# Gated projections of three layers as seven block products instead of eight

## The chip, the cores and the metric

The kernel runs on one core of a Trainium2 chip. One launch computes three transformer blocks one after the other. The metric is the time of one execution on the device in microseconds; the median of three runs is 3114.38 us (3113.82 to 3119.32).

## The reference, cut to what matters

All three blocks end in a feed-forward layer on 512 tokens with 1024 features and 2816 hidden features. In three of the four layers the hidden features have no convolution in front, and it is these three that change:

```python
h2 = rms_norm(x, g_ffn[layer])                  # 512 x 1024
gate = jnp.einsum('bsd,df->bsf', h2, w_gate[layer])   # 1024 x 2816
up = jnp.einsum('bsd,df->bsf', h2, w_up[layer])       # 1024 x 2816
x = x + jnp.einsum('bsf,fd->bsd', jax.nn.silu(gate) * up, w_down[layer])
```

Two of them are the two layers of the second block, the third is the one layer of the third block (there gate and up are the two halves of one matrix `w_ffn_in`). The feed-forward layer of the first block has a convolution and keeps its code.

## The kernel before, in words

Data lie transposed: features on the 128 partitions, the T = 512 tokens along the free axis. An array of 1024 features is KD = 8 tiles of 128 x 512. Products are made to float32 accuracy out of three matmuls: each operand is split into a rounded part (`hi`, in the matmul's own format) and the rest (`lo`), and TensorE adds hi*hi, lo*hi and hi*lo in PSUM (`three_passes`, lines 229 to 231).

The hidden features of a gated layer are cut into FF_CHUNKS = 11 chunks of 256 columns. A weight chunk is a unit of 2048 words for each partition, 1 MB, and there are two of them for each chunk, gate and up. A unit goes through a ring with two slots: SyncE issues its load (`Units.load`), ScalarE rounds it to `w_hi` (`Units.round`, line 294), VectorE makes the rest `w_lo` (`Units.rest`, line 300), TensorE uses it and frees the slot.

`Gated.multiply` runs, for each chunk, gate and up, two 128-column tiles each, eight feature tiles, three passes: 2 x 2 x 8 x 3 = 96 matmuls of 512 columns into four PSUM banks; even chunks use banks 0 to 3, odd ones 4 to 7. `Gated.finish` (VectorE) then multiplies the banks in place by the tokens' norm factor `stat` (line 784), and makes `hidden = silu(gate) * up` (line 794), where ScalarE made the silu out of the bank (`Gated.activate`, line 767). Every engine runs its own program in the order in which it is written, and they meet at semaphores. `Gated.round` and `Gated.rest` write ScalarE's and VectorE's order: split the units of the next chunk, then finish this one.

Around the gated stage in `dense_chain` and `chain_into_states` stand `Rows` (the output projection ahead of it and the down projection behind it, with `FIRST` as the order of the banks at the start) and `Norm`. At the seam from `Rows` to `Gated`, `Norm.residuals` on VectorE adds each bank to the residual (line 622) and makes the rests `h_lo` of the normed activations (line 631, `rest`); TensorE's first gated chunk waits for each of these rests, then for the sum of squares (line 665, `sum_squares`) before `total_up`. GpSimd (POOL in the profile) does nothing in these stages.

## Time and profile before

| | |
|---|---|
| median of three runs | 3114.38 us |
| span of the profiled execution, first to last instruction | 3109.0 us |
| around the span, to the median | 5.4 us |
| TensorE matmul busy | 97% of the span |
| VectorE busy | 55% |
| ScalarE busy | 40% |
| GpSimd busy | 9% |

The busy time of an engine is the time in which one of its instructions stood in the record. The profile was taken on one execution; a row of it names the line of the kernel, the engine, the operation, what it wrote and read, the shapes and a duration. Where an instruction waits for something that is no semaphore, its record is longer, since the wait is inside.

The gated stages of the three layers that change run from 989.5 to 1229.7, from 1670.5 to 1910.7 and from 2723.1 to 2963.3 us of the span.

### The profile page before, as it was taken

To read this page: it belongs to the slowest core of one execution; us is meant where nothing else is said; L and a number is where in the kernel's file an instruction comes from. 1 tells how busy PE (TensorE), PEld (TensorE's weight loads), DVE (VectorE), ACT (ScalarE), POOL (GpSimd) and SP (SyncE) were. 2 spreads that over 40 slices of the span, in tenths; PEclk is the share of its full clock that TensorE was granted. 3 is DMA by queue.
4 is the path that set the end of the run, shared out by engine and by line. 5 is a ranking of instruction groups with operands and counts; after the bars stand their busy time and mean duration, and the time that the engine had idled before them with its cause. 6 is when DMAs were issued, how large, how long until landed. Compare 5 with 4: busy or idle time off the path is not lost. (4 is left out here: it accounts for less than half of the span.)

```text
span 3109.0 us, 38750 instructions
## 1 busy us (share of the span) xinstructions
PE 3011.2 (97%) x14886; PEld 2507.5 (81%) x14886; DVE 1709.2 (55%) x2567; ACT 1231.3 (40%) x1740; POOL 290.6 (9%) x270
## 2 busy tenths in 40 slices
PE   8999999999989999999989999999999999999998
PEld 6788888888778888888878888888767888788887
DVE  4465766457775434359675334376646665453432
ACT  3454433334474222243563222246544644232222
POOL 0010000007300000009100000000200122200000
PEclk9989999999999999999999999999999999999998
DMA  4312222222113322222123332223244442422221
GB/s 161 96 42 69 95 93 96 95 97 82 43 49 106 98 94 95 95 84 95 26 68 97 100 102 96 95 83 131 86 136 156 132 146 85 176 98 96 95 95 54
DMA packets 186056, 298.04 MB, mean 96 GB/s; under 512 B 12173, under 2 KB 112224, under 8 KB 185273
## 3 DMA queue, kind: packets, MB, share of 16 engines
q1 hardware_dynamic: 185913, 296.11, 29.0%
q8 instruction: 92, 1.51, 0.2%
q14 instruction: 51, 0.42, 0.0%
HBM read 272.87 MB, written 14.80 MB: 93 GB/s over the span
## 5 line engine op out<-in xcount | busy, mean ns | idle before, releaser
L300 DVE TENSOR_TENSOR w_lo<-ring,w_hi 128x2048 fp32r<-128x2048 f32 (+2 forms) x224 | 511.4, 2283 | 590.9 <-ACT w_hi L294 590.8
L229 PE MATMUL psum<-h_hi,w_hi 128*128 128x512 f32 x1888 | 742.1, 393 | 2.6 <-SPq L102 1.9
L231 PE MATMUL psum<-h_hi,w_lo 128*128 128x512 f32 x1888 | 735.0, 389 | 0.0
L230 PE MATMUL psum<-h_lo,w_hi 128*128 128x512 f32 x1888 | 734.8, 389 | 0.0
L294 ACT ACTIVATE w_hi<-ring 128x2048 fp32r<-128x2048 f32 (+2 forms) x224 | 423.4, 1890 | 651.4 <-PE psum L231 626.7
L229 PEld LDWEIGHTS psum<-h_hi,w_hi 128*128 128x128 f32 x1888 | 354.5, 188 | 84.9 <-issue 10.1
L230 PEld LDWEIGHTS psum<-h_lo,w_hi 128*128 128x128 f32 x1888 | 354.5, 188 | 74.7 <-issue 2.4
L231 PEld LDWEIGHTS psum<-h_hi,w_lo 128*128 128x128 f32 x1888 | 354.4, 188 | 74.6
L229 PE MATMUL psum<-s_hi,w_hi 128*128 128x512 f32 x1024 | 403.4, 394 | 7.1 <-DVE w_lo L300 1.8
L231 PE MATMUL psum<-s_hi,w_lo 128*128 128x512 f32 x1024 | 401.5, 392 | 0.0
L230 PE MATMUL psum<-s_lo,w_hi 128*128 128x512 f32 x1024 | 398.6, 389 | 0.0
L229 PE MATMUL psum<-w_hi,h_hi 128*128 128x512 f32 (+2 forms) x736 | 286.3, 389 | 3.7 <-DVE residual L2501 2.7
L231 PE MATMUL psum<-w_hi,h_lo 128*128 128x512 f32 (+2 forms) x736 | 278.9, 379 | 0.0
L230 PE MATMUL psum<-w_lo,h_hi 128*128 128x512 f32 (+2 forms) x736 | 278.6, 378 | 0.0
L407 DVE TENSOR_TENSOR s_lo<-work,s_hi 128x1024 fp32r<-128x1024 f32 x63 | 77.9, 1236 | 325.5 <-ACT s_hi L401 325.4
L229 PEld LDWEIGHTS psum<-s_hi,w_hi 128*128 128x128 f32 x1024 | 192.4, 188 | 49.4 <-DVE w_lo L300 3.4
L231 PEld LDWEIGHTS psum<-s_hi,w_lo 128*128 128x128 f32 x1024 | 192.3, 188 | 43.8
L230 PEld LDWEIGHTS psum<-s_lo,w_hi 128*128 128x128 f32 x1024 | 192.3, 188 | 42.5
L401 ACT ACTIVATE s_hi<-work 128x1024 fp32r (+1 forms) x63 | 66.7, 1059 | 395.9 <-PE psum L231 382.9
L229 PEld LDWEIGHTS psum<-w_hi,h_hi 128*128 128x128 f32 x736 | 139.1, 189 | 30.2 <-ACT residual L2467 2.9
L231 PEld LDWEIGHTS psum<-w_hi,h_lo 128*128 128x128 f32 x736 | 138.9, 189 | 26.1
L230 PEld LDWEIGHTS psum<-w_lo,h_hi 128*128 128x128 f32 x736 | 139.1, 189 | 25.8 <-issue 2.4
(473 smaller groups left out, 3541.6 us busy)
## 6 DMA issues: line engine op xcount, KB each, us to landing
ring<-in_w_in SPq DMA_DIRECT2D x66, 1024.0 KB, 5.1
ring<-in_w_up SPq DMA_DIRECT2D x44, 1024.0 KB, 5.2
...
```

The lines of the kernel that those rows point to most:

```text
L229: nc.tensor.matmul(bank, l_hi, r_hi, start=start, stop=False)
L230: nc.tensor.matmul(bank, l_hi, r_lo, start=False, stop=False)
L231: return nc.tensor.matmul(bank, l_lo, r_hi, start=False, stop=stop)
L294: self.core.nc.scalar.activation(hi, self.core.raw(s, a)[:, :, 0:n], ACT.Copy).then_inc(r.rounded[s], 1)
L300: self.core.nc.vector.tensor_tensor(lo, self.core.raw(s, a)[:, :, 0:n], hi.bitcast(F32), ALU.subtract).then_inc(r.split[s], 1)
L401: self.core.nc.scalar.activation(self.core.s_hi[:, s, :, :], self.src[:, bass.ds(4 * c + 2 * half, 2), :], ACT.Copy).then_inc(self.source_ ...
L407: return self.core.nc.vector.tensor_tensor(self.core.s_lo[:, s, :, :], self.src[:, bass.ds(4 * c + 2 * half, 2), :], self.core.s_hi[:, s, ...
```

## The change

The class `Seven` takes the place of `Gated` in the three layers. Chunks 0 and 1 keep the old form. For chunks 2 to 10 the two weight units are cut into four blocks of 512 features x 256 columns (b11 and b21 are the upper and lower feature half of gate, b12 and b22 those of up), and the activations into four blocks of 512 features x 256 tokens. Seven block products (j = 0 to 6), each of 2 x 4 x 3 = 24 matmuls of 256 columns, replace 96 matmuls of 512 columns, so a chunk has 168.

The sums of blocks that this takes are made by GpSimd. `Seven.on_pool`: once in a layer the normed activations (two instructions of 128x2048) and four sums of them, s1 to s4 (128x1024 each). `combine`, for each chunk: t3, the new b12, t2 and the new b21, 128x1024 each; t3 of the next chunk waits until VectorE has made the rest of block 4 of this chunk, b21 until it has made that of block 1 of its own chunk. `cross`, for each chunk: an addition and a multiplication of 128x512.

ScalarE rounds seven blocks of 128x1024 (`round_block`) instead of two units of 128x2048, and copies four partial results out of PSUM (`keep`). VectorE makes seven rests (`rest_block`), and adds, scales and multiplies the partial results (`add_gate`, `scale_gate`, `add_up`, `scale_up`, `make_low` for the first 256 tokens, `scale_high` and `make_high` for the other 256). Blocks are rounded three products ahead. `gate_low` exists once, so `keep` of product 0 waits for `make_low` of the chunk before; TensorE's product 2 writes the bank that this `keep` reads, and product 6 the one of `keep` of product 4.

```diff
 class Rows:
     SEMS = ("source_rounded",)
     FIRST = (4, 5, 6, 7, 0, 1, 2, 3)
+    BEHIND_SEVEN = (4, 5, 6, 7, 3, 0, 1, 2)
...
 class Gated:
     SEMS = ("scaled", "silus", "made", "biased", "convolved", "conv_steps")
     STARTS = {"made": CT + 1}
+    PLAIN = FF_CHUNKS
...
-        self.units = ring.take((FF_CHUNKS,) * 2, (CT * FF_CHUNKS,) * 2)
+        self.units = ring.take((self.PLAIN,) * 2, (CT * self.PLAIN,) * 2)
...
-        walk(sp, FF_CHUNKS, visit)
+        walk(sp, self.PLAIN, visit)
...
+class Seven(Gated):
+    PLAIN = 2
...
+    PRODUCTS = 7
+    BLOCK = UNIT // 2
+    HALF_T = T // 2
+    HALF_K = KD // 2
+    HIDDEN_SIDES = 6
...
+        self.b11 = ring_at(gate_raw, K, H)
+        self.b12 = work(13312, K, H), ring_at(gate_raw + self.BLOCK, K, H)
+        self.b21 = work(20480, K, H), ring_at(up_raw, K, H)
+        self.b22 = work(21504, K, H), ring_at(up_raw + self.BLOCK, K, H)
+        self.t3, self.t2 = work(22528, K, H), work(23552, K, H)
...
+        self.gate_low, self.up_low, self.gate_high, self.up_high = (work(KF * T + n * T, 2, H) for n in range(4))
...
+    def raw_of(self, n):
+        q, j, p = self.of(n)
+        return (self.b11, self.b21[p], self.t2, self.b12[p], self.t3, self.b22[p], self.b21[p])[j]
+    def moving(self, j, k):
+        K, H, h = self.HALF_K, self.HALF_T, (self.core.h_hi, self.core.h_lo)
+        first, second, last = ([v[:, a + k, lo:lo + H] for v in h] for a, lo in ((0, 0), (K, 0), (K, H)))
+        pick = lambda s: [v[:, k, :] for v in s]
+        return (first, second, pick(self.s2_split), pick(self.s1_split), pick(self.s3_split), pick(self.s4_split), last)[j]
+    def bank_of(self, n):
+        q, j, p = self.of(n)
+        gate, up, both = self.banks(q)
+        return (both, gate, both, up, both, up, both)[j]
+    def on_pool(self, pool):
+        g, K, H, norm = self.core.nc.gpsimd, self.HALF_K, self.HALF_T, self.norm
+        for n in range(2):
+            pool.wait_ge(norm.residual, K * (n + 1))
+            ks = slice(K * n, K * (n + 1))
+            g.tensor_tensor(self.h[:, ks, :], self.core.x[:, ks, :], norm.gain[:, ks].unsqueeze(2).broadcast_to([P, K, T]),
+                            ALU.mult).then_inc(self.gained, 1)
+        pool.wait_ge(self.gained, 2)
+        h11, h21 = self.h[:, 0:K, 0:H], self.h[:, 0:K, H:T]
+        h12, h22 = self.h[:, K:KD, 0:H], self.h[:, K:KD, H:T]
+        g.tensor_tensor(self.s1, h21, h22, ALU.add).then_inc(self.sums, 1)
+        pool.wait_ge(self.sums, 1)
+        g.tensor_tensor(self.s2, self.s1, h11, ALU.subtract).then_inc(self.sums, 1)
+        pool.wait_ge(self.sums, 2)
+        g.tensor_tensor(self.s4, h12, self.s2, ALU.subtract).then_inc(self.sums, 1)
+        g.tensor_tensor(self.s3, h11, h21, ALU.subtract).then_inc(self.sums, 1)
+        for q in range(self.chunks):
+            self.combine(pool, q)
+            if q:
+                self.cross(pool, q - 1)
+        self.cross(pool, self.chunks - 1)
+    def combine(self, pool, q):
+        g, p = self.core.nc.gpsimd, (q + self.PLAIN) % 2
+        n, loaded = self.PRODUCTS * q, 16 * (q // 2 + 1)
+        pool.wait_ge(self.in_22[p], loaded)
+        pool.wait_ge(self.in_12[p], loaded)
+        if q:
+            pool.wait_ge(self.split, n - self.PRODUCTS + 4 + 1)
+        g.tensor_tensor(self.t3, self.b22[p], self.b12[p], ALU.subtract).then_inc(self.combined, 1)
+        pool.wait_ge(self.in_11, 16 * (q + 1))
+        pool.wait_ge(self.combined, 4 * q + 1)
+        g.tensor_tensor(self.b12[p], self.b12[p], self.b11, ALU.subtract).then_inc(self.combined, 1)
+        g.tensor_tensor(self.t2, self.t3, self.b11, ALU.add).then_inc(self.combined, 1)
+        pool.wait_ge(self.split, n + 1 + 1)
+        pool.wait_ge(self.combined, 4 * q + 3)
+        g.tensor_tensor(self.b21[p], self.b21[p], self.t2, ALU.subtract).then_inc(self.combined, 1)
+    def cross(self, pool, q):
+        g = self.core.nc.gpsimd
+        pool.wait_ge(self.kept, 4 * q + 4)
+        g.tensor_tensor(self.up_high, self.up_high, self.gate_high, ALU.add).then_inc(self.crossed, 1)
+        pool.wait_ge(self.crossed, 2 * q + 1)
+        g.tensor_tensor(self.up_high, self.up_high, self.stat_half(1), ALU.mult).then_inc(self.crossed, 1)
+    def product(self, pe, n):
+        core, K, H = self.core, self.HALF_K, self.HALF_T
+        q, j, _ = self.of(n)
+        self.wait_bank_free(pe, q, j)
+        if q == 0 and 2 <= j <= 5:
+            pe.wait_ge(self.sum_split, (1, 2, 4, 3)[j - 2])
+        before = {2: 1, 4: 2, 5: 3, 6: 4}
+        if j in before:
+            pe.wait_ge(self.kept, 4 * q + before[j])
+        pe.wait_ge(self.split, n + 1)
+        slot = self.weight_slot(n)
+        for m in range(2):
+            for k in range(K):
+                at = slot % 2 * self.BLOCK + k * CHUNK_COLS + m * P
+                weight = [w[:, slot // 2, at:at + P] for w in (core.w_hi, core.w_lo)]
+                bank, (l_hi, l_lo), (r_hi, r_lo) = self.bank_of(n)[:, m * H:(m + 1) * H], weight, self.moving(j, k)
+                for i, (left, right) in enumerate(((l_hi, r_hi), (l_hi, r_lo), (l_lo, r_hi))):
+                    mm = core.nc.tensor.matmul(bank, left, right, start=(j in (0, 1, 3) and m + k + i == 0),
+                                               stop=(k == K - 1 and i == 2), skip_group_check=True)
+        mm.then_inc(self.multiplied, 1)
+    def round_block(self, act, n):
+        q, j, p = self.of(n)
+        if n < 4:
+            self.units.wait_used(act, n // 2, CT * self.PLAIN)
+        else:
+            act.wait_ge(self.multiplied, self.slot_before(n) + 1)
+        if j == 0:
+            act.wait_ge(self.in_11, 16 * (q + 1))
+        elif j in (1, 5):
+            act.wait_ge((self.in_21 if j == 1 else self.in_22)[p], 16 * (q // 2 + 1))
+        else:
+            act.wait_ge(self.combined, 4 * q + {4: 1, 3: 2, 2: 3, 6: 4}[j])
+        self.core.nc.scalar.activation(self.slot_view(self.core.w_hi, n), self.raw_of(n), ACT.Copy).then_inc(self.rounded, 1)
+    def rest_block(self, dve, n):
+        dve.wait_ge(self.rounded, n + 1)
+        hi, lo = self.slot_view(self.core.w_hi, n), self.slot_view(self.core.w_lo, n)
+        self.core.nc.vector.tensor_tensor(lo, self.raw_of(n), hi.bitcast(F32), ALU.subtract).then_inc(self.split, 1)
+    def keep(self, act, n):
+        q, j, _ = self.of(n)
+        to = {0: self.gate_low, 2: self.up_low, 3: self.gate_high, 4: self.up_high}.get(j)
+        if to is None:
+            return
+        act.wait_ge(self.multiplied, n + 1)
+        if j == 0:
+            act.wait_ge(self.made, CT + 1 + CT * (q + self.PLAIN - 1) + 1)
+        if j == 3:
+            act.wait_ge(self.made, CT + 1 + CT * (q + self.PLAIN))
+        self.core.nc.scalar.activation(to, self.tiles(self.bank_of(n)), ACT.Copy).then_inc(self.kept, 1)
+    def silu_low(self, act, q):
+        act.wait_ge(self.low_steps, 4 * q + 2)
+        self.core.nc.scalar.activation(self.gate_low, self.gate_low, ACT.Silu).then_inc(self.low_silus, 1)
+    def silu_high(self, act, q):
+        act.wait_ge(self.high_scaled, q + 1)
+        act.wait_ge(self.crossed, 2 * q + 1)
+        self.core.nc.scalar.activation(self.gate_high, self.tiles(self.banks(q)[2]), ACT.Silu).then_inc(self.high_silus, 1)
+    def add_gate(self, dve, q):
+        dve.wait_ge(self.kept, 4 * q + 1)
+        dve.wait_ge(self.multiplied, self.PRODUCTS * q + 2)
+        self.core.nc.vector.tensor_tensor(self.gate_low, self.gate_low, self.tiles(self.banks(q)[0]), ALU.add
+                                          ).then_inc(self.low_steps, 1)
+    def scale_gate(self, dve, q):
+        dve.wait_ge(self.low_steps, 4 * q + 1)
+        self.core.nc.vector.tensor_tensor(self.gate_low, self.gate_low, self.stat_half(0), ALU.mult).then_inc(self.low_steps, 1)
+    def add_up(self, dve, q):
+        dve.wait_ge(self.kept, 4 * q + 2)
+        dve.wait_ge(self.multiplied, self.PRODUCTS * q + 6)
+        self.core.nc.vector.tensor_tensor(self.up_low, self.up_low, self.tiles(self.banks(q)[1]), ALU.add
+                                          ).then_inc(self.low_steps, 1)
+    def scale_up(self, dve, q):
+        dve.wait_ge(self.low_steps, 4 * q + 3)
+        self.core.nc.vector.tensor_tensor(self.up_low, self.up_low, self.stat_half(0), ALU.mult).then_inc(self.low_steps, 1)
+    def make_low(self, dve, q):
+        dve.wait_ge(self.low_silus, q + 1)
+        dve.wait_ge(self.low_steps, 4 * q + 4)
+        self.core.nc.vector.tensor_tensor(self.hidden_half(q, 0), self.gate_low, self.up_low, ALU.mult).then_inc(self.made, 1)
+    def scale_high(self, dve, q):
+        dve.wait_ge(self.multiplied, self.PRODUCTS * (q + 1))
+        both = self.tiles(self.banks(q)[2])
+        self.core.nc.vector.tensor_tensor(both, both, self.stat_half(1), ALU.mult).then_inc(self.high_scaled, 1)
+    def make_high(self, dve, q):
+        dve.wait_ge(self.high_silus, q + 1)
+        dve.wait_ge(self.crossed, 2 * q + 2)
+        self.core.nc.vector.tensor_tensor(self.hidden_half(q, 1), self.gate_high, self.up_high, ALU.mult).then_inc(self.made, 1)
+    def round(self, act, following):
+        units, norm = self.units, self.norm
+        norm.split(act, lambda: units.round(act, 0, 1, CT))
+        norm.squares(act)
+        units.round(act, 1, 0, CT)
+        norm.take_root(act)
+        units.round(act, 1, 1, CT)
+        self.activate(act, 0, 0)
+        for i in range(3):
+            self.round_sum(act, i)
+        self.round_block(act, 0)
+        self.round_block(act, 1)
+        self.activate(act, 1, 1)
+        self.round_block(act, 2)
+        self.round_sum(act, 3)
+        for n in range(self.total):
+            q, j, _ = self.of(n)
+            if n:
+                self.keep(act, n - 1)
+            if n + 3 < self.total:
+                self.round_block(act, n + 3)
+            if j == 1 and q:
+                self.silu_high(act, q - 1)
+            if j == 4:
+                self.silu_low(act, q)
+            if n == self.total - 2:
+                act.wait_ge(self.multiplied, self.total - 2)
+                following.round_first(act)
+        self.silu_high(act, self.chunks - 1)
+        act.wait_ge(self.multiplied, self.total)
+    def rest(self, dve, following):
+        units, norm = self.units, self.norm
+        norm.residuals(dve, lambda: units.rest(dve, 0, 1))
+        norm.sum_squares(dve)
+        units.rest(dve, 1, 0)
+        norm.mean(dve)
+        norm.invert(dve)
+        units.rest(dve, 1, 1)
+        self.finish(dve, 0, 0)
+        for i in range(3):
+            self.rest_sum(dve, i)
+        self.rest_block(dve, 0)
+        self.rest_block(dve, 1)
+        self.finish(dve, 1, 1)
+        self.rest_block(dve, 2)
+        self.rest_sum(dve, 3)
+        for n in range(self.total):
+            q, j, _ = self.of(n)
+            if n + 3 < self.total:
+                self.rest_block(dve, n + 3)
+            if j == 0 and q:
+                self.end_chunk(dve, q - 1)
+            if j == 2:
+                if q:
+                    self.make_high(dve, q - 1)
+                self.add_gate(dve, q)
+            if j == 3:
+                self.scale_gate(dve, q)
+            if j == 6:
+                self.add_up(dve, q)
+            if n == self.total - 2:
+                following.rest_first(dve)
+        self.end_chunk(dve, self.chunks - 1)
+        self.make_high(dve, self.chunks - 1)
+    def end_chunk(self, dve, q):
+        self.scale_high(dve, q)
+        self.scale_up(dve, q)
+        self.make_low(dve, q)
...
+    kind = Gated if conv else Seven
...
-                         paired=conv is not None)
+                         Rows.FIRST if conv else Rows.BEHIND_SEVEN, paired=conv is not None)
...
-            if final:
-                finish.load(sp)
             gated.load(sp)
             rows_down.load(sp)
+            if final:
+                gated.wait_raw_done(sp)
+                finish.load(sp)
...
+            if not conv:
+                gated.on_pool(pool)
...
+        gated = Seven(ring, norm, gate, up, hidden, None, own("gated", Seven.SEMS))
+        rows_down = Rows(ring, hidden, KF, down, own("down", Rows.SEMS), gated.hidden_ready, gated.banks_free,
+                         Rows.BEHIND_SEVEN)
...
-            rider.load_small(sp)
             gated.load(sp)
             rows_down.load(sp)
+            rider.load_small(sp)
...
+            gated.on_pool(pool)
+            gated.wait_raw_done(pool)
             rider.on_pool(pool)```

On VectorE the changed program stands as follows around one chunk. The first piece is the kernel before in the middle layer's last chunks (L300 makes a unit's rest, L784 scales a bank, L794 makes hidden), the second is `Seven` in the same layer (L1090 `rest_block`, L1131 `add_gate`, L1136 `scale_gate`, L1141 `add_up`, L1156 `scale_high`, L1146 `scale_up`, L1151 `make_low`).

```order
L300 TENSOR_TENSOR w_lo<-ring,w_hi 128x2048 x2
L784 TENSOR_TENSOR psum<-psum,work 128x512 x3
L794 TENSOR_TENSOR work<-work,psum 128x512
L784 TENSOR_TENSOR psum<-psum,work 128x512
L794 TENSOR_TENSOR work<-work,psum 128x512
```

```order
L1131 TENSOR_TENSOR work<-work,psum 128x512
L1090 TENSOR_TENSOR w_lo<-work,w_hi 128x1024
L1136 TENSOR_TENSOR work<-work 128x512
L1090 TENSOR_TENSOR w_lo<-ring,w_hi 128x1024 x2
L1090 TENSOR_TENSOR w_lo<-work,w_hi 128x1024
L1141 TENSOR_TENSOR work<-work,psum 128x512
L1090 TENSOR_TENSOR w_lo<-ring,w_hi 128x1024
L1156 TENSOR_TENSOR psum<-psum,work 128x512
L1146 TENSOR_TENSOR work<-work 128x512
L1151 TENSOR_TENSOR work<-work 128x2x256
```

Eight instructions of a chunk became fourteen; the scaling and the last product, which read PSUM, became in part instructions that read two operands in SBUF.

On GpSimd the same layer's program gets the following, where it had nothing (L991 the normed activations, L996 to L1001 the sums, L1015 to L1022 `combine`, L1027 and L1029 `cross`). It is a piece of the difference between the two programs.

```order
+L991 TENSOR_TENSOR work<-residual,constants 128x2048 x2
+L996 TENSOR_TENSOR work<-work 128x1024
+L998 TENSOR_TENSOR work<-work 128x1024
+L1000 TENSOR_TENSOR work<-work 128x1024
+L1001 TENSOR_TENSOR work<-work 128x1024
+L1015 TENSOR_TENSOR work<-work 128x1024
+L1018 TENSOR_TENSOR work<-work,ring 128x1024
+L1019 TENSOR_TENSOR work<-work,ring 128x1024
+L1022 TENSOR_TENSOR work<-work 128x1024
```

The first six of these stand at the seam in which VectorE makes residual and norm, the last four come once for each of the nine chunks.

## Rows read from the trace of the kernel before

**Rows 1.** The page: busy time, share of the span, instructions of each engine.
```profile
PE 3011.2 (97%) x14886; PEld 2507.5 (81%) x14886; DVE 1709.2 (55%) x2567; ACT 1231.3 (40%) x1740; POOL 290.6 (9%) x270
```

**Rows 2.** Two gated stages: length, busy time of PE, PEld, DVE, ACT, POOL, clock.
```profile
989.50:1229.70 240.20, 240.20 (x1059) 198.54 (x1058) 106.64 (x106) 66.55 (x60) 0.00 (x0) 1.00 0.30 96
2723.10:2963.30 240.20, 240.20 (x1060) 198.50 (x1059) 106.67 (x106) 65.26 (x59) 0.00 (x0) 1.00 0.29 96
```

**Rows 3.** Longest waits of the first gated stage: us in total, times, longest.
```profile
ACT w_hi L294 <- PE psum L231: 126.3, 19, 9.0
DVE w_lo L300 <- ACT w_hi L294: 121.5, 21, 8.6
```

**Rows 4.** Timeline around 720 us, PE, then its weight loads: start, us.
```profile
719.96 0.40 PE L1041 MATMUL psum<-indexer_I-3079_3080 96*128 96x256 f32 x2
720.20 0.40 PE L229 MATMUL psum<-w_hi,h_hi 128*128 128x512 f32 x1
...
719.74 0.42 PEld L1041 LDWEIGHTS psum<-indexer_I-3079_3080 96*128 96x128 f32 x2
720.08 0.19 PEld L229 LDWEIGHTS psum<-w_hi,h_hi 128*128 128x128 f32 x1
```

**Rows 5.** Groups by line and shape, first gated stage: busy us, mean ns.
```profile
L784 DVE TENSOR_TENSOR psum<-psum,work 128x512 f32<-128x512 f32 x43 | 27.7, 691 | 0.0
L767 ACT ACTIVATE work<-psum 128x512 f32<-128x512 f32 x22 | 13.0, 598 | 30.3 <-DVE psum L784 27.2 <-issue 3.0
L665 DVE TENSOR_TENSOR work<-work 128x512 f32<-128x512 f32 x7 | 4.8, 692 | 0.6
L407 DVE TENSOR_TENSOR s_lo<-work,s_hi 128x1024 fp32r<-128x1024 f32 x1 | 1.2, 1225 | 3.7 <-ACT s_hi L401 3.7
L401 ACT ACTIVATE s_hi<-work 128x1024 fp32r<-128x1024 f32 x1 | 1.1, 1061 | 4.8 <-PE psum L231 4.8
```

**Rows 6.** Groups by line and shape, whole span, GpSimd.
```profile
L1460 POOL TENSOR_TENSOR normed<-normed,ring 128x256 f32<-128x256 f32 x16 | 11.7, 731 | 63.1 <-DVE ring L1510 63.1
L4170 POOL TENSOR_TENSOR work<-work,constants 128x1024 f32<-128x1024 f32 x4 | 7.5, 1898 | 0.0
```

**Rows 7.** Timeline, GpSimd beside VectorE at 2667, 2205 and 2632 us.
```profile
2667.04 2.56 POOL L541 TENSOR_TENSOR work<-work 128x512 f32<-128x512 f32 x2
2668.46 3.28 DVE L300 TENSOR_TENSOR w_lo<-ring,w_hi 128x2048 fp32r<-128x2048 f32 x1 [7.87 <-ACT w_hi L294]
2669.55 3.35 POOL L541 TENSOR_TENSOR work<-work 128x512 f32<-128x512 f32 x1
...
2205.03 1.78 DVE L3399 TENSOR_TENSOR work<-work 128x512 f32<-128x512 f32 x1
2206.22 1.74 POOL L3522 TENSOR_TENSOR work<-work 128x512 f32<-128x512 f32 x1
...
2631.70 1.31 POOL L4333 TENSOR_TENSOR normed<-normed,work 128x512 f32<-128x512 f32 x1
2632.14 1.95 DVE L407 TENSOR_TENSOR s_lo<-work,s_hi 128x1024 fp32r<-128x1024 f32 x1
```

**Rows 8.** Timeline at 3098 us: VectorE with one operand in PSUM, GpSimd.
```profile
3097.93 3.38 DVE L1215 SCALAR_TENSOR_TENSOR work<-psum,work 128x512 f32<-128x512 f32 x5
3098.76 2.50 POOL L1200 TENSOR_TENSOR work<-work 128x512 f32<-128x512 f32 x2 [415.21 <-ACT work L1192]
```

**Rows 9.** Timeline of VectorE at the seam ahead of the first gated stage.
```profile
987.60 1.41 DVE L631 SCALAR_TENSOR_TENSOR h_lo<-residual,constants,h_hi 128x512 fp32r<-128x512 f32 x2
...
995.29 2.28 DVE L300 TENSOR_TENSOR w_lo<-ring,w_hi 128x2048 fp32r<-128x2048 f32 x1
997.50 5.48 DVE L665 TENSOR_TENSOR work<-work 128x512 f32<-128x512 f32 x7
```

**Rows 10.** Two stretches with gaps on PE, columns as in rows 2.
```profile
880.00:890.00 10.00, 6.99 (x56) 6.34 (x55) 4.98 (x17) 3.96 (x9) 0.00 (x0) 1.00 0.13 29
890.10:893.30 3.20, 3.18 (x13) 2.27 (x12) 2.43 (x15) 2.50 (x7) 0.00 (x0) 0.50 0.07 17
```

More of the change, by code:

```diff
@@ L702, in __init__ @@
         self.conv = conv
-        self.units = ring.take((FF_CHUNKS,) * 2, (CT * FF_CHUNKS,) * 2)
+        self.units = ring.take((self.PLAIN,) * 2, (CT * self.PLAIN,) * 2)
         self.scaled, self.silus, self.made, self.biased, self.convolved, self.conv_steps = sems
-        self.scratch = self.core.work(KF * T, 4 * CT, T)
+        self.held = 2 * CT if conv else CT
+        self.scratch = self.core.work(KF * T, 2 * self.held, T)
     def load(self, sp):
@@ L748, in visit @@
                     units.used(mm, half)
-        walk(pe, FF_CHUNKS, visit, first=1)
+        walk(pe, self.PLAIN, visit, first=1)
     def round_first(self, act):
@@ L764, in activate @@
             hold(act, self.scaled, 2 * CT * c + n + 1)
-            to = scratch[:, 2 * CT * j + n, :]
+            to = scratch[:, self.held * j + n, :]
             if self.conv is None:
@@ L799, in convolve @@
             dve.wait_ge(self.biased, 2 * CT * c + n + 1)
-            s = scratch[:, 2 * CT * j + n, :]
+            s = scratch[:, self.held * j + n, :]
             for back in range(1, width):
@@ L1222, in dense_chain @@
     hidden = core.work(0, KF, T)
+    kind = Gated if conv else Seven
     parts = [("ring", Ring.SEMS, Ring.STARTS), ("out", Rows.SEMS, {}), ("norm", Norm.SEMS, {}),
-             ("gated", Gated.SEMS, Gated.STARTS), ("down", Rows.SEMS, {})]
+             ("gated", kind.SEMS, kind.STARTS), ("down", Rows.SEMS, {})]
     if after:
@@ L1253, in dense_chain @@
         norm = Norm(core, ones, rows_out, gain, None, own("norm", Norm.SEMS))
-        gated = Gated(ring, norm, gate, up, hidden, conv, own("gated", Gated.SEMS))
+        gated = kind(ring, norm, gate, up, hidden, conv, own("gated", kind.SEMS))
         rows_down = Rows(ring, hidden, KF, down, own("down", Rows.SEMS), gated.hidden_ready, gated.banks_free,
-                         paired=conv is not None)
+                         Rows.FIRST if conv else Rows.BEHIND_SEVEN, paired=conv is not None)
         if after:
@@ L3644, in chain_into_states @@
     parts = [("ring", Ring.SEMS, Ring.STARTS), ("out", Rows.SEMS, {}), ("norm", Norm.SEMS, {}),
-             ("gated", Gated.SEMS, Gated.STARTS), ("down", Rows.SEMS, {}), ("norms", TwoNorms.SEMS, {}),
+             ("gated", Seven.SEMS, Seven.STARTS), ("down", Rows.SEMS, {}), ("norms", TwoNorms.SEMS, {}),
              ("columns", Columns.SEMS, {}), ("states", States.SEMS, {}), ("turn", Turn.SEMS, {})]
@@ L3656, in chain_into_states @@
         norm = Norm(core, ones, rows_out, gain, None, own("norm", Norm.SEMS))
-        gated = Gated(ring, norm, gate, up, hidden, None, own("gated", Gated.SEMS))
-        rows_down = Rows(ring, hidden, KF, down, own("down", Rows.SEMS), gated.hidden_ready, gated.banks_free)
+        gated = Seven(ring, norm, gate, up, hidden, None, own("gated", Seven.SEMS))
+        rows_down = Rows(ring, hidden, KF, down, own("down", Rows.SEMS), gated.hidden_ready, gated.banks_free,
+                         Rows.BEHIND_SEVEN)
         norms = TwoNorms(core, ident, ones, rows_down, first, second, words, own("norms", TwoNorms.SEMS))
```

119 lines of the change are left out of this document (116 added, 3 removed).

## The prediction, made before the changed kernel ran

> **What bounds the kernel now.** I read the page first: matmuls fill 97% of the span [rows 1]. Then the stretches: each of the three gated stages lasts 240.2 us, PE is busy in all of it at full clock, VectorE in 107 us, ScalarE in 67, GpSimd not at all [rows 2]. The waits agree: the helpers wait for PE, VectorE for ScalarE's rounding and that for PE to free a slot, up to 9 us at a time [rows 3]. So here the time is the matmuls' own: 240.2 / 11 = 21.84 us a chunk, 227 ns for each of 1056 matmuls of 512 columns. Last I read what the trace has of the new shapes, and of GpSimd beside VectorE.
>
> **What the change takes from TensorE.** 168 matmuls of 256 columns for 96 of 512. Two such matmuls stand in a dense stream: from 719.96 to the start of the next at 720.20, 0.12 us each, with a weight load in front of each that starts early enough [rows 4]. A product is 24 x 0.12 = 2.88 us, a chunk 7 x 2.88 = 20.16. If nothing else is late, that is 1.68 us less in each of 27 chunks (nine in each of three layers): -45 us.
>
> **What it adds on the helpers.** Nearest rows: rounding a block 1.06 us on ScalarE, a copy out of PSUM 0.6 (the silus I take at the same), the rest of a block 1.22 on VectorE, 0.69 for 512 words [rows 5], 0.65 when the next instruction follows at once (five in 3.38 us [rows 8]). On GpSimd 256 words with two full operands take 0.73 us and 512 take 1.28 (two in 2.56) [rows 6, 7]. A block of 1024 is not in the trace. From below stands 1.90 for 1024 words with one operand repeated [rows 6], from above 2 x 1.28 = 2.56; the step from 256 to 512, 0.55 for 256 words, gives 1.28 + 2 x 0.55 = 2.4, and I take 2.35.
>
> The Trainium skill's GPSIMD Engine Reference (section 3.1, elementwise, side by side) has 4497 ns for an addition of 2048 words, so as an estimate 2.25 for a block; by it the sum below would be 10 us lower.
>
> Alone these fit: VectorE 7 x 1.22 + 7 x 0.65 = 13 us a chunk, GpSimd 4 x 2.35 + 2 x 1.28 = 12, ScalarE 7 x 1.06 + 6 x 0.6 = 11, all below 20. But they do not stand alone. GpSimd's instruction and a VectorE one with two operands in SBUF exclude each other. VectorE's rest of a unit, wanted at 2668.46 while GpSimd ran until 2669.60, took 3.28 instead of 2.29; GpSimd's next, wanted at 2669.55, took 3.35 and ended 1.16 after VectorE's end. Where both want on, they take turns: 512 words take 1.78 and 1.74 instead of 0.69 and 1.28. The rest of a block of 1024 words took 1.95, ending 1.08 after GpSimd's end [rows 7]. With one operand in PSUM VectorE is not held: five in 3.38 us with GpSimd at work beside them [rows 8]. Before, GpSimd was idle in these stages, so nobody met this. Now all seven rests and four of the 512-word instructions of a chunk meet it (`add_gate`, `add_up` and `scale_high` read PSUM).
>
> **The ring that this closes.** Prices behind a wait, from rows 7: GpSimd 1.15 for 512 and 2.25 for a block, VectorE 1.1 for a block and 0.55 for 512; ScalarE as above, with about 0.1 where one engine wakes another. The times are from the start of a chunk's first product, in the state that repeats. GpSimd ends b21 of this chunk at 2.7 us. The rest of block 3 waited for it: 3.8. `cross` adds: 4.95; `scale_up` 5.5; `cross` multiplies: 6.65; `make_low` 7.2; only now may ScalarE copy product 0 out: 7.9. TensorE could have begun product 2 at 5.76 and stands still for 2.2 us. ScalarE rounds block 4: 9.0; its rest: 10.25. That releases GpSimd's t3: 12.65; rest of 5 behind it: 13.75; b12: 16.0; `make_high` 16.55; t2: 18.8; rest of 6: 19.9; `scale_gate` 20.5; `silu_low` 21.2; behind it on ScalarE the copy of product 4: 21.8, which lets TensorE begin product 6; it ends at 24.7. ScalarE rounds block 1 of the next chunk: 22.9; rest 24.1; rest of block 2: 25.2; b21 behind it: 27.45, which is 2.75 after the next chunk's start. The ring closes at 24.75 us, and no matmul is in it. The first chunk has no `make_low` to wait for and comes out near 20.5; the state is reached from it in one step, since its b21 already ends 2.7 into the next. The last has no blocks of a next chunk: 20.16 + 2.2 = 22.4. A layer: 20.5 + 7 x 24.75 + 22.4 = 216.2 against 9 x 21.84 = 196.6: +19.6.
>
> **The seam ahead of it.** GpSimd's two instructions of 128x2048 (3.7 each, twice 1.90 at most [rows 6]) and four sums now fall among VectorE's rests of h and the squares [rows 9], all with two operands in SBUF, and TensorE's first chunk waits for each of these rests. From the first rest, 987.60: rest 0 to 0.65, GpSimd to 4.35, rest 1 to 5.0, four residual additions and rests 2 to 5 by turns, 0.65 each, to 10.2, GpSimd to 13.9, rest 6 to 14.55, s1 16.8, rest 7 17.45, s2 19.7, rest of the up unit 21.85, s4 24.1, first addition of squares 24.65, s3 26.9, six more additions at 0.8 31.7, the first t3 among them 33.95. TensorE's second half of chunk 0 thus begins at 21.85; before, it began 48 x 0.227 = 10.9 us after 989.5 [rows 2], at 12.8. After one column tile (24 x 0.227 = 5.45) it wants the sum of squares, at 27.3 instead of 18.25; before it was there (the seven additions ended 15.4 after the same start), now it comes at 33.95. Delay 9.05 + 6.65 = 15.7 us a layer. Chunk 1 then has its units in time.
>
> The end of the stage, with three banks in use and the others free, I cost at nothing: the first down unit is rounded while products 5 and 6 run, and the last silu has 4.8 us of matmuls into other banks above it. The moved small loads have over 100 us.
>
> **The sum.** (19.6 + 15.7) x 3 = +106 us. The profiled span of 3109.0 becomes 3215; with the 5.4 us around it, 3220 against the median of 3114.38. With a block at 1.90 on GpSimd (four in each of seven rings, four at the seam, 0.45 each) it is 43 less, 3177; with 2.56 it is 20 more, 3240. If only half of the seam's delay comes, 23 less. The likeliest case's own range is 3155 to 3245.
>
> **Rivals.**
> - *VectorE and GpSimd don't hold each other up* (place: blocks in `work` and `ring`; price: all of the above). Then make_low ends 5.1 us after the chunk's start, under 5.76, the copies are in time, and TensorE decides: 3114 - 45 = 3069. It is decided where the ring falls under 21.84: with four blocks on GpSimd in it, under 1.63 us a block, and no row shows that. Against it: rows 7. For it: the shapes there are not these. Chance 0.10. The Trainium skill's page TensorE: Matmul & The Clock Gate (section Back-to-back issue gap) has 262 cycles for 256 columns, 109 ns; by it this rival would end at 3019, but rows 4 show 120.
> - *The turns pack without loss.* Then a chunk is the exclusive time alone: VectorE 7 x 1.08 + 4 x 0.55 = 9.8, GpSimd 4 x 2.25 + 2 x 1.15 = 11.3, together 21.1, which is 20 us less over 27 chunks; with the seam's 47, 3141. For it: slack of three products in the rounding. Against it: in the ring each step waits for the one before through semaphores, whoever has the turn. 0.08.
> - *The clock falls as well.* The ring leaves PE busy 20.16 of 24.75, 81%, with gaps of 2.2, 0.8 and 1.6 us. A stretch at 70% was followed by 3.2 us at half clock, 1.2 GHz [rows 10]. One such fall in each of 24 chunks costs at most 1.6 us: +38, 3258. Part of it would hide, since PE is not in the ring. 0.06.
> - *The weight loads become the bound.* A load takes 0.19 us; if a matmul of 256 columns had to wait for all of it from the start of the matmul in front, a chunk would take 168 x 0.2 = 33.6, the kernel 3430. Against it: the load at 720.08 takes 0.19 and its matmul starts at 720.20 [rows 4]. 0.03.
>
> **How the numbers follow.** Forecast 0.73. Faster by over 0.2% (about 6 us, what a measurement of this kernel can tell from no change): the first rival and a little of the second, 0.12; within it 0.03; slower 0.85. The range, 3130 to 3270, takes in the second and third rival and leaves out the first and the last.
>
> **What would show it.** Right: the gated stages grow from 240 to about 275 us; rests of blocks on VectorE average 1.5 us or more where 1.22 is their own time, GpSimd's blocks stand at 2.4 to 3.5; PE waits ahead of products 2 and 6 for ScalarE's `keep`; at the seam PE waits for h_lo and then for the sum of squares. Wrong: PE without gaps at 0.12 us a matmul and stages near 225 us (no exclusion), or matmuls of 256 columns at 0.2 us.

## The result and the profile after

The changed kernel takes 3233.98 us (median of 4 runs, 3232.20 to 3235.98) against 3114.10 of before: ratio 1.0385, 95% interval 1.0372 to 1.0398. The profiled execution has a span of 3230.4 us, 121.4 more than before.

The page after: busy time, share of the span, instructions of each engine [rows 1].
```profile
PE 3016.9 (93%) x16830; PEld 2591.8 (80%) x16830; DVE 2092.4 (65%) x2741; ACT 1380.4 (43%) x1995; POOL 769.1 (24%) x450
```
TensorE stands busy as long as before (3011.2 us [rows 1]), although it has fewer columns of matmuls to do, and it no longer fills the span; part of its work now runs at a granted clock of 0.50 (shown at the seam and in the last section). Next the windows of the changed kernel, columns as in rows 2: the first and the third gated stage up to the first matmul of the down projection; in the second stage its two plain chunks and, last, nine products' chunks.
```profile
987.57:1268.66 281.09, 245.03 (x1708) 228.60 (x1706) 233.27 (x163) 115.86 (x144) 157.04 (x60) 0.94 0.25 79
2805.86:3084.26 278.40, 239.37 (x1708) 223.89 (x1706) 233.19 (x163) 114.56 (x143) 157.27 (x60) 0.97 0.24 80
1709.65:1770.51 60.86, 47.84 (x196) 37.14 (x195) 50.59 (x38) 23.25 (x27) 28.37 (x10) 0.94 0.27 87
1770.51:1988.41 217.90, 191.19 (x1513) 186.94 (x1512) 182.76 (x125) 92.61 (x117) 129.13 (x51) 0.97 0.25 78
```
The first two chunks of that stage in the kernel before:
```profile
1670.50:1714.96 44.46, 44.46 (x195) 36.42 (x194) 27.55 (x29) 19.13 (x21) 0.00 (x0) 1.00 0.30 95
```
A stage was 240.2 us with PE busy in all of it [rows 2]; it is 278 to 281 now. The two plain chunks take 60.9 us instead of 44.5, +16.4; the nine others with the end 217.9 instead of 195.8 (240.3 - 44.5), +22.1.

Three of the longest waits of the first stage's nine chunks after (us in total, times, longest); before, the longest waits went back to PE [rows 3].
```profile
ACT work L1117 <- DVE work L1151: 47.1, 8, 5.9
POOL work L1015 <- DVE w_lo L1090: 36.0, 8, 10.7
PE psum L1064 <- ACT work L1117: 25.0, 19, 1.9
```
L1117 is `keep`, L1151 `make_low`, L1015 t3, L1090 `rest_block`: ScalarE's copy waits for VectorE, GpSimd for VectorE, PE for ScalarE's copy.

One chunk of the second layer, from its first product at 1888.86: timeline of GpSimd, then VectorE, then two of ScalarE's copies (start, us). L1022 is b21, L1027 and L1029 `cross`, L1018 b12, L1019 t2; L1146 `scale_up`, L1161 `make_high`; the copies are those of products 0 and 4.
```profile
1888.11 3.34 POOL L1022 TENSOR_TENSOR ring<-ring,work 128x1024 f32<-128x1024 f32 x1 [5.12 <-DVE w_lo L1090]
1891.41 2.28 POOL L1027 TENSOR_TENSOR work<-work 128x512 f32<-128x512 f32 x1
1893.77 1.60 POOL L1029 TENSOR_TENSOR work<-work 128x512 f32<-128x512 f32 x1
1898.98 2.37 POOL L1015 TENSOR_TENSOR work<-work 128x1024 f32<-128x1024 f32 x1 [3.61 <-DVE w_lo L1090]
1901.49 3.19 POOL L1018 TENSOR_TENSOR work<-work,ring 128x1024 f32<-128x1024 f32 x1
1904.65 2.85 POOL L1019 TENSOR_TENSOR work<-work,ring 128x1024 f32<-128x1024 f32 x1
...
1890.15 2.38 DVE L1090 TENSOR_TENSOR w_lo<-ring,w_hi 128x1024 fp32r<-128x1024 f32 x1 [0.39 <-ACT w_hi L1080]
...
1893.06 1.18 DVE L1146 TENSOR_TENSOR work<-work 128x512 f32<-128x512 f32 x1
1894.34 1.58 DVE L1151 TENSOR_TENSOR work<-work 128x512 f32<-128x512 f32 x1
...
1899.02 3.42 DVE L1090 TENSOR_TENSOR w_lo<-ring,w_hi 128x1024 fp32r<-128x1024 f32 x1 [0.21 <-ACT w_hi L1080]
1902.36 2.88 DVE L1161 TENSOR_TENSOR work<-work 128x512 f32<-128x512 f32 x1
...
1896.01 0.60 ACT L1117 ACTIVATE work<-psum 128x512 f32<-128x512 f32 x1 [5.89 <-DVE work L1151]
...
1909.76 0.58 ACT L1117 ACTIVATE work<-psum 128x512 f32<-128x512 f32 x1
```
Read it as turns. The rest at 1899.02, wanted just after t3 had begun, ends at 1902.44, 1.09 after t3's end at 1901.35; b12, wanted at 1901.49, ends at 1904.68, 2.24 after that rest; `make_high` 0.56 after b12; t2 2.26 after `make_high`. A record of 3.4 us is 2.3 us of waiting and 1.1 of work. These are the prices of the forecast (1.1, 2.25, 0.55). Ends in us from the chunk's start:

| | forecast | here |
|---|---|---|
| b21 | 2.7 | 2.6 |
| `make_low` | 7.2 | 7.1 |
| copy of product 0 (PE begins product 2) | 7.9 | 7.8 |
| t3 | 12.65 | 12.5 |
| t2 | 18.8 | 18.6 |
| copy of product 4 (PE begins product 6) | 21.8 | 21.5 |
| next b21 | 27.45 | 27.1 |
| period | 24.75 | 24.51 |

All 21 chunks in the middle of the three layers take 24.50 to 24.55 us, the first of each layer 20.24.

### The profile page after: what moved, and what is told of

The parts are those of the page before. It is cut to its first block and busy times, and to the rows that moved or that the text cites. A ratio compares the mean times of both kernels' runs of the same rounds, so it can differ in the third digit from the quotient of the medians.

```text
span 3230.4 us, 43233 instructions
## 1 busy us (share of the span) xinstructions
PE 3016.9 (93%) x16830; PEld 2591.8 (80%) x16830; DVE 2092.4 (65%) x2741; ACT 1380.4 (43%) x1995; POOL 769.1 (24%) x450
## 5 line engine op out<-in xcount | busy, mean ns | idle before, releaser
L300 DVE TENSOR_TENSOR w_lo<-ring,w_hi 128x2048 fp32r<-128x2048 f32 (+2 forms) x170 | 395.8, 2328 | 237.1 <-ACT w_hi L294 237.0
L294 ACT ACTIVATE w_hi<-ring 128x2048 fp32r<-128x2048 f32 (+2 forms) x170 | 319.9, 1882 | 287.0 <-PE psum L231 273.9
L229 PE MATMUL psum<-h_hi,w_hi 128*128 128x512 f32 x1024 | 413.8, 404 | 22.2 <-DVE h_lo L632 12.6
L229 PE MATMUL psum<-s_hi,w_hi 128*128 128x512 f32 x1024 | 404.1, 395 | 12.4 <-DVE w_lo L300 7.1
L230 PE MATMUL psum<-h_lo,w_hi 128*128 128x512 f32 x1024 | 403.6, 394 | 0.0
L231 PE MATMUL psum<-h_hi,w_lo 128*128 128x512 f32 x1024 | 403.3, 394 | 0.0
L231 PE MATMUL psum<-s_hi,w_lo 128*128 128x512 f32 x1024 | 400.7, 391 | 0.0
L229 PE MATMUL psum<-w_hi,h_hi 128*128 128x512 f32 (+2 forms) x736 | 286.0, 389 | 2.9 <-DVE residual L2880 1.9
L231 PE MATMUL psum<-w_hi,h_lo 128*128 128x512 f32 (+2 forms) x736 | 278.6, 379 | 0.0
L1064 PE MATMUL psum<-h_hi,w_hi 128*128 128x256 f32 x864 | 247.6, 287 | 24.5 <-ACT work L1117 24.5
L229 PEld LDWEIGHTS psum<-h_hi,w_hi 128*128 128x128 f32 x1024 | 195.1, 190 | 78.3 <-DVE h_lo L632 16.7
L1090 DVE TENSOR_TENSOR w_lo<-work,w_hi 128x1024 fp32r<-128x1024 f32 x114 | 195.9, 1729 | 77.1 <-ACT w_hi L1080 77.1
L1064 PE MATMUL psum<-h_lo,w_hi 128*128 128x256 f32 x864 | 244.8, 283 | 0.0
L1064 PE MATMUL psum<-h_hi,w_lo 128*128 128x256 f32 x864 | 244.8, 283 | 0.0
L229 PEld LDWEIGHTS psum<-s_hi,w_hi 128*128 128x128 f32 x1024 | 192.9, 188 | 58.0 <-DVE w_lo L300 9.4
L230 PEld LDWEIGHTS psum<-h_lo,w_hi 128*128 128x128 f32 x1024 | 195.3, 191 | 42.4 <-issue 3.2
L231 PEld LDWEIGHTS psum<-h_hi,w_lo 128*128 128x128 f32 x1024 | 194.9, 190 | 41.6
L231 PEld LDWEIGHTS psum<-s_hi,w_lo 128*128 128x128 f32 x1024 | 192.7, 188 | 43.0
```

What stands on the lines that cost most here:

```text
L229: nc.tensor.matmul(bank, l_hi, r_hi, start=start, stop=False)
L230: nc.tensor.matmul(bank, l_hi, r_lo, start=False, stop=False)
L231: return nc.tensor.matmul(bank, l_lo, r_hi, start=False, stop=stop)
L294: self.core.nc.scalar.activation(hi, self.core.raw(s, a)[:, :, 0:n], ACT.Copy).then_inc(r.rounded[s], 1)
L300: self.core.nc.vector.tensor_tensor(lo, self.core.raw(s, a)[:, :, 0:n], hi.bitcast(F32), ALU.subtract).then_inc(r.split[s], 1)
L1064: mm = core.nc.tensor.matmul(bank, left, right, start=(j in (0, 1, 3) and m + k + i == 0), stop=(k == K - 1 and i == 2), skip_group_check= ...
```

## The experiments

Each ran beside the kernel before on the same chip (its median there 3111 to 3117 us, so ratios compare better than times).

**VectorE's second operand from PSUM.** In the seven rests and the four 512-word instructions with two operands in SBUF, except those four in the last chunk (the products are then not the reference's; only the time is asked):
```diff
-self.core.nc.vector.tensor_tensor(lo, self.raw_of(n), hi.bitcast(F32), ALU.subtract).then_inc(self.split, 1)
+self.core.nc.vector.tensor_tensor(lo, self.raw_of(n), self.psum_side(self.HALF_K), ALU.subtract).then_inc(self.split, 1)
...
+def psum_side(self, n):
+    return self.core.bank(3)[:, 0:self.HALF_T].unsqueeze(1).broadcast_to([P, n, self.HALF_T])
```
Expected: 

> Changed: in chunks 2 to 9 the second SBUF operand of VectorE's seven block rests, of scale_gate, scale_up, make_low and make_high is replaced by an unused PSUM bank read repeatedly, so the rests and products are not the reference's; shapes, counts, semaphores and all of GpSimd's work stay. Theory (VectorE instructions with two SBUF operands and GpSimd exclude each other, and this closes the ring of 24.5 us): GpSimd's blocks fall to about 2.35 us, VectorE's rests to 1.2, TensorE decides, steady chunks near 20.2 us, about 33 us less a layer, 3234 - 100 = 3135. Rival (the ring is closed by semaphores and by GpSimd's own length, whoever shares the port): chunks stay near 24.5 us, 3234. Between: a ring without exclusion but longer than TensorE's 20.16 gives 21 to 23 us a chunk, 3155 to 3195.

Measured: 3131.74 us, ratio 1.0054 (1.0033 to 1.0076). The windows of one chunk, and groups by line and shape of the first layer's nine (busy us, mean ns):
```profile
1072.08:1092.09 20.01, 20.01 (x171) 20.01 (x169) 12.82 (x15) 10.27 (x13) 12.16 (x7) 1.00 0.34 106
```
```profile
L1090 DVE TENSOR_TENSOR w_lo<-work,psum 128x1024 fp32r<-128x1024 f32 x37 | 45.1, 1221 | 42.6 <-ACT w_hi L1080 42.6
L1019 POOL TENSOR_TENSOR work<-work,ring 128x1024 f32<-128x1024 f32 x8 | 19.3, 2408 | 0.0
```
The same groups in the changed kernel:
```profile
L1090 DVE TENSOR_TENSOR w_lo<-work,w_hi 128x1024 fp32r<-128x1024 f32 x37 | 64.1, 1744 | 26.7 <-ACT w_hi L1080 26.7
L1019 POOL TENSOR_TENSOR work<-work,ring 128x1024 f32<-128x1024 f32 x8 | 23.3, 2911 | 0.0
```
GpSimd had the same work and every semaphore stayed, yet each chunk but the last is 20.01 us and PE has no gap in it. So neither GpSimd's length nor the links alone make the 24.5; the exclusion does, and only for two operands in SBUF. The Trainium skill's page SBUF — State Buffer (section Who interferes with whom) states this lock and names that case; these rows agree with it, 1.22 against 1.74 us for the same rest.

**One ScalarE copy more, in the ring and out of it.** The same copy of 128x512, 21 times, to a buffer nobody reads:
```diff
 if j == 4:
+    if 0 < q < self.chunks - 1:
+        act.wait_ge(self.low_steps, 4 * q + 2)
+        self.core.nc.scalar.activation(self.dummy, self.dummy, ACT.Copy)
     self.silu_low(act, q)
```
```diff
 self.silu_high(act, q - 1)
+if q < self.chunks - 1:
+    self.core.nc.scalar.activation(self.dummy, self.dummy, ACT.Copy)
```
In the ring, expected: 

> One more copy of 128x512 on ScalarE ahead of silu_low, behind the same wait, in chunks 3 to 9 (0.6 to 0.65 us, 21 times in the program); it writes a buffer nobody reads. Theory (silu_low, then the copy of product 4, stand on the ring of waits): each of these chunks grows by 0.6 to 0.7 us, +13 to +15 us, 3247 to 3249. Rival (the time is a sum of turns of VectorE and GpSimd that pack, and ScalarE has slack): 3234, within 3 us.

Out of it, expected: 

> The same copy of 128x512 on ScalarE, 21 times, but behind silu_high, when the ring as worked out runs through GpSimd's t3 and b12. Theory (no ScalarE work there is on the ring): 3234, within 3 us. Rival (more work on any helper costs its time): +13 us, 3247.

Measured: 3247.99 us (ratio 1.0425, 1.0405 to 1.0446) and 3234.37 (1.0382, 1.0363 to 1.0401), where the changed kernel has 3233.98 and 1.0385. ScalarE's timeline: the copy in the ring with `silu_low` behind it (L1122), then the copy out of it:
```profile
1844.54 0.63 ACT L1190 ACTIVATE work<-work 128x512 f32<-128x512 f32 x1 [2.32 <-DVE work L1137]
1845.08 0.61 ACT L1122 ACTIVATE work<-work 128x512 f32<-128x512 f32 x1
```
```profile
1845.86 0.63 ACT L1188 ACTIVATE work<-work 128x512 f32<-128x512 f32 x1
```
In the ring a steady chunk goes from 24.52 to 25.04 us, by the 0.54 between the two starts; out of it, it stays at 24.52. The same work on an engine that is 40% busy costs all of itself or nothing, by its place. The 21 chunks together are 11.3 us longer, of 14.0 between the two medians; where the rest lies is not shown.

**One link cut.** `gate_low` twice, so that `keep` of product 0 need not wait for `make_low`:
```diff
+self.gate_lows = self.gate_low, work(24576, 2, H)
...
 if j == 0:
+    act.wait_ge(self.made, CT + 1 + CT * (q + self.PLAIN - 2) + 1 if q else CT + 1 + CT * (self.PLAIN - 1) + 1)
+if j == 2 and q:
     act.wait_ge(self.made, CT + 1 + CT * (q + self.PLAIN - 1) + 1)
```
Expected: 

> gate_low exists twice and changes by chunk, so the copy of product 0 no longer waits for make_low of the chunk before. Theory (ring): the rest of block 4 follows make_low on VectorE at 8.3 us instead of 10.25 and all behind it moves by 1.95 us: steady chunks 22.6 us, 21 rings, 3234 - 41 = 3193; product 2 begins at 5.76 us. Rival (turns of VectorE and GpSimd fill the 24.5 us whatever the links): 3234.

Measured: 3186.14 us, ratio 1.0231 (1.0213 to 1.0248). PE's waits for ScalarE's copies (here L1120) in the first stage's nine chunks:
```profile
PE psum L1065 <- ACT work L1120: 15.2, 8, 2.3
```
They were 25.0 us, 19 times. Product 2 begins at 5.76 us in every chunk, and what is left stands ahead of product 6 and, once, in the last chunk. The middle chunks of the first stage take 24.0, 21.4 and 22.5 us by turns, 22.8 in the mean of seven (expected 22.6). The size was right; that the state repeats only after three chunks was not foreseen.

**GpSimd's blocks shorter.** t3, b12, t2 and b21 on the first 768 of 1024 words:
```diff
-g.tensor_tensor(self.t3, self.b22[p], self.b12[p], ALU.subtract).then_inc(self.combined, 1)
+g.tensor_tensor(self.t3[:, 0:3], self.b22[p][:, 0:3], self.b12[p][:, 0:3], ALU.subtract).then_inc(self.combined, 1)
...
```
Expected: 

> GpSimd's t3, b12, t2 and b21 work on 768 of their 1024 words; the last quarter of the products' weights is left as loaded. VectorE, ScalarE and TensorE do all they did. Theory (four blocks of GpSimd in the ring at 2.28 us): each 0.56 us shorter, chunk 22.3 us, 21 rings, 3234 - 47 = 3187. Rival (TensorE or VectorE alone): 3234; and if the turns are only partly paid, 3205 to 3225.

Measured: 3175.33 us, ratio 1.0203 (1.0185 to 1.0222). Groups of GpSimd in the second layer here, then in the changed kernel (its L1019 takes 2.91, as shown above for the first layer):
```profile
L1019 POOL TENSOR_TENSOR work<-work,ring 128x768 f32<-128x768 f32 x8 | 19.0, 2371 | 0.0
L1015 POOL TENSOR_TENSOR work<-ring 128x768 f32<-128x768 f32 x4 | 7.4, 1849 | 22.1 <-DVE w_lo L1090 22.1
```
```profile
L1015 POOL TENSOR_TENSOR work<-ring 128x1024 f32<-128x1024 f32 x4 | 9.6, 2400 | 21.6 <-DVE w_lo L1090 21.6
```
Each block is 0.54 or 0.55 shorter in these two groups and the chunk 2.18 (22.34 us): all four stand in the ring, whole. The kernel fell 12 us below the expected 3187: in each layer the second chunk (21.3 us) is shorter by about 1 us more, and so, in the mean of the layers, are the plain chunks and the last.

**The sums behind the norm.**
```diff
 def on_pool(self, pool):
     g, K, H, norm = self.core.nc.gpsimd, self.HALF_K, self.HALF_T, self.norm
+    pool.wait_ge(norm.inverted, 1)
```
Expected: 

> GpSimd's gain and sums wait for the inverted root of the norm, so they no longer fall among the rests of h and the additions of squares. Theory (the two chunks ahead of the products take 17 us more because GpSimd and VectorE take turns there): these chunks go back to about 44 us, 15 to 17 us less a layer, 3184 to 3189; the sums are then due about 20 us after the root and the products want them some 27 us after it. Rival (the delay is the order of the new instructions on VectorE and ScalarE, or TensorE's clock): 3234. If the sums come too late, product 2 of the first chunk waits instead and 5 to 10 us a layer of the gain go, 3200 to 3220.

Measured: 3216.98 us, ratio 1.0326 (1.0303 to 1.0348). VectorE's additions of squares at the seam, and PE's wait ahead of product 0:
```profile
1716.69 5.47 DVE L666 TENSOR_TENSOR work<-work 128x512 f32<-128x512 f32 x7
```
```profile
PE psum L1065 <- DVE w_lo L1091: 5.4, 1, 5.4
```
The additions take 5.47 us as before, where the changed kernel has 11.66, and the plain chunks are back at 44.45 us, so that delay was GpSimd's instructions among the rests and additions. But two thirds of it are paid again: PE waits 5.4 us ahead of product 0 for the rest of block 0, which stands behind the sums' rests, and the first two chunks take 23.2 and 25.6 us.

**The blocks ahead of the late sums**, the two `round_block` and `rest_block` calls moved before the loop over the sums:
```diff
-for i in range(3):
-    self.round_sum(act, i)
 self.round_block(act, 0)
 self.round_block(act, 1)
+for i in range(3):
+    self.round_sum(act, i)
```
Expected: 

> As with the late sums, but the first two blocks are rounded and their rests taken ahead of the sums on ScalarE and VectorE. Theory (the 5.8 us that TensorE waited there ahead of product 0, and the 3 us more in the first chunk, are this order, not GpSimd's late sums themselves): products begin at once behind the plain chunks, 3 to 6 us less a layer than the late sums alone, 3200 to 3208; what is left over the 3184 of the full gain is the first chunk, which waits for the sums. Rival (the sums are too late by their own length): 3217.

Measured: 3210.62 us, ratio 1.0317 (1.0297 to 1.0337), not told apart from the one before and a little above the 3200 to 3208 expected. The wait ahead of product 0 was that order, since it is gone; but product 2 begins 6.6 us late and the first chunk takes 28.5 us. Sums that come so late are paid at one place or another; whether by their turns or by the order behind them, these two runs do not separate.

**All block work on VectorE.** GpSimd does nothing in the stage; `combine` (0 to 3 are t3, b12, t2, b21), `cross` and the four sums are VectorE's, and ScalarE makes h in eight copies; blocks 0 and 1 stand ahead of the sums, as in the run before. In `rest`, per product:
```diff
+if j == 1:
+    self.combine(dve, q, 3)
+    if q:
+        self.cross(dve, q - 1, 1)
...
+if 3 <= j <= 5 and q + 1 < self.chunks:
+    self.combine(dve, q + 1, j - 3)
 if j == 6:
     self.add_up(dve, q)
+    self.cross(dve, q, 0)
```
Expected: 

> GpSimd does nothing in the stage: h comes from ScalarE in eight copies with gain behind the norm's root, and the sums, t3, b12, t2, b21 and the two steps of cross stand on VectorE, spread over the products. VectorE's work is then 11 blocks of 1.12 to 1.22 us and 9 of 512 words of 0.63 to 0.69 a chunk, 18.0 to 19.6 us, under the 20.01 us of TensorE that the PSUM experiment showed. Theory (only the exclusion of GpSimd and VectorE costs): the two plain chunks at 44 us, nine chunks of 20.01, 16.5 us less a layer than before plus 0 to 2 at the end: 3114 - 45 = 3066 to 3075. Rival (VectorE becomes the bound, 90 to 98% busy with waits in between): 21 to 21.8 us a chunk, 3090 to 3115.

Measured: 3124.96 us, ratio 1.0027 (1.0016 to 1.0038), which neither side had. The window of one chunk, and the wait of PE in the nine chunks of the first stage (L1123 is `keep`):
```profile
1075.00:1096.10 21.10, 20.26 (x171) 20.05 (x170) 18.14 (x21) 10.24 (x14) 0.00 (x0) 1.00 0.30 101
```
```profile
PE psum L1070 <- ACT work L1123: 11.8, 9, 4.0
```
The stage takes 241.1 us, where the kernel before has 240.2; its chunks take 21.1 us, the first 25.6. PE's wait is again for `keep` of product 0 behind `make_low`, 1 us a chunk: an order, not VectorE's length, since it has 3 us free.

**The same with its orders mended.** `gate_low` twice; h and the sums earlier; the end of plain chunk 1 behind the rests of blocks 2 to 4; and on ScalarE (and alike on VectorE) in the last chunk, `late` being product `total - 5`:
```diff
 if n:
     self.keep(act, n - 1)
+if n == late + 1:
+    self.round_block(act, n + 2)
-if n + 3 < self.total:
+if n + 3 < self.total and n != late:
     self.round_block(act, n + 3)
```
Expected: 

> As the version with all block work on VectorE, and besides: gate_low twice; h from ScalarE and the sums ahead of the plain chunks' ends; blocks 2 and 3 and the sums' rests ahead of the end of plain chunk 1; in the last chunk the rounding of block 5 no longer stands in front of the copy of product 2 on ScalarE. Theory (each gap that TensorE shows in the vector version is one of these orders: 1.0 us ahead of product 2 in seven chunks, 5.6 in the first, 2.7 in the last, 1.1 at the end): plain chunks 44.2 us, nine chunks of 20.0, end 0.2 to 1, 15 us less a layer than before, 3112 - 46 = 3066 to 3080. Rival (VectorE at 90% of the time is the bound itself): chunks stay near 21 us, 3095 to 3115.

Measured: 3068.31 us (3065.43 to 3072.36), ratio to before 0.9862 (0.9844 to 0.9880): 1.4% faster than the kernel before. Windows of the first stage and of one chunk:
```profile
989.93:1214.73 224.80, 224.73 (x1708) 216.49 (x1706) 201.05 (x218) 121.91 (x152) 0.00 (x0) 1.00 0.31 99
1074.42:1094.43 20.01, 20.01 (x171) 20.01 (x170) 18.42 (x21) 10.58 (x14) 0.00 (x0) 1.00 0.34 106
```
PE has no gap, with VectorE busy in 18.42 of 20.01 us. Seven products instead of eight are worth what the first term said (-45 us, here -43); in the changed kernel the ring, the seam and the ends hide it. Between this and the run with PSUM operands lie 63 us (60 by the ratios): that run's plain chunks (17 a layer) and its ends (3.6) are longer.

## Why the prediction came out right, step by step

- **TensorE, 2.88 us a product.** Right: the products start 2.83 to 2.88 apart where nothing waits. The 20.16 of a chunk is 20.01 where TensorE decides (119 ns a matmul), against 21.76 before.
- **The exclusion and its prices.** Right, and shown: the PSUM operands take it away, and the turns ended as priced.
- **The ring.** Right: 24.52 for 24.75, and each test of membership (a copy in or out of it, a link cut, four shorter blocks) moved it by what it names. The first chunk is 20.24 for 20.5. The last is 24.0 for 22.4 (25.6 in the first layer, see the last section): the step left out that the last two blocks go to other slots, so that ScalarE stands at the rounding of block 5 until product 3 has ended, with the copy of product 2, for which product 4 waits, behind it. ScalarE there, in the second layer:
```profile
1976.19 1.06 ACT L1080 ACTIVATE w_hi<-work 128x1024 fp32r<-128x1024 f32 x1 [4.58 <-PE psum L1064]
1977.15 0.58 ACT L1117 ACTIVATE work<-psum 128x512 f32<-128x512 f32 x1
```
  PE waits 1.63 us there, as also with the PSUM operands; with that order mended the gap is gone.
- **The seam, 15.7 us.** The mechanism was right, the size 0.4 to 1.5 us too small (16.1 to 17.2). Timeline of the second layer, VectorE, then GpSimd [rows 9]:
```profile
1716.76 7.53 DVE L632 SCALAR_TENSOR_TENSOR h_lo<-residual,constants,h_hi 128x512 fp32r<-128x512 f32 x3
1724.22 4.47 DVE L300 TENSOR_TENSOR w_lo<-ring,w_hi 128x2048 fp32r<-128x2048 f32 x1
1728.61 11.66 DVE L666 TENSOR_TENSOR work<-work 128x512 f32<-128x512 f32 x7
...
1716.92 4.05 POOL L991 TENSOR_TENSOR work<-residual,constants 128x2048 f32<-128x2048 f32 x1 [5.01 <-DVE residual L623]
```
  The seven additions take 11.66 us instead of 5.48. PE waits 7.1 us for the rests of h and the up unit (forecast 9.05) and 5.9 for the sum of squares (6.65): together 13.0, less than forecast. On top came the clock, the third rival's mechanism in a place it did not name:
```profile
1737.60:1744.40 6.80, 3.98 (x8) 2.50 (x9) 6.07 (x4) 3.47 (x3) 2.12 (x1) 0.50 0.08 13
```
  From inside the last of five gaps of 1.1 to 5.9 us the granted clock was 0.50, 1.2 GHz, for 6.8 us; PE worked in 4.0 of them, so some 2 us are lost. The other 1.4 of the 16.4 lie mostly at the edges of the gaps, where records of neighbouring matmuls don't overlap as they do in a dense stream (by 0.16 us). In the first and the third layer the clock fell twice at this place (1000.3 to 1010.5 and 1017.4 to 1024.2, 2826.4 to 2829.8 and 2836.7 to 2840.1). So the sum is nearer than its parts: that waits which came out shorter and a fall of the clock that nobody had counted nearly cancel is luck.
- **The end of the stage, costed at nothing.** Wrong by 1.8 us a layer (2.05 from the last product to the first matmul of down, 0.23 before). Timeline of VectorE and ScalarE there:
```profile
1985.38 2.98 DVE L300 TENSOR_TENSOR w_lo<-ring,w_hi 128x2048 fp32r<-128x2048 f32 x1 [0.33 <-ACT w_hi L294]
...
1981.48 0.63 ACT L1121 ACTIVATE work<-work 128x512 f32<-128x512 f32 x1 [1.67 <-DVE work L1136]
1982.01 0.58 ACT L1117 ACTIVATE work<-psum 128x512 f32<-128x512 f32 x1
1982.49 1.05 ACT L402 ACTIVATE s_hi<-work 128x1024 fp32r<-128x1024 f32 x1
1983.44 1.91 ACT L294 ACTIVATE w_hi<-ring 128x2048 fp32r<-128x2048 f32 x1
```
  Products 5 and 6 do stand beside the rounding of the down unit, as argued, but ScalarE comes to it late, behind `silu_low` and the copy of product 4, which end the ring; and its rest meets `cross`. With the orders mended, and nothing on GpSimd, 0.35 us are left.
- **The sum.** Over the three stages +117.4 us, forecast +106: 5.5 more from the end of the stage, 2.6 from the seam, 2.3 because a chunk of before takes 21.76 us (the forecast divided the whole stage by 11), 1 from the last chunks less what the ring was shorter. The other 4 of the 121.4 lie outside these stages, most of all between the second and the third (817.5 us for 812.3), where the granted clock stood at 0.50 for 20.4 us instead of 10.3; whether the change brings that on, no run shows.
- **The rivals.** No exclusion had 3069; that is what the kernel takes once nothing meets GpSimd and the orders are mended (3068), while the exclusion taken out of the chunks alone left 3132. Turns without loss would have had 21.1 us a chunk, not 24.52. The clock fell, at the seam and in the chunks (last section). Weight loads as the bound at 0.2 us a matmul: the matmuls start 119 ns apart in the mended kernel. The load unit is busy in all of the 20.01 us there; whether it has a part in the 119, no run shows.
